# A ring of four upper tiles in the output projection, weights laid out like their buffers, and expert tiles requested at other points

## The edit

- The upper parts of `w_o` have a ring of four tiles instead of eight. Tile n of sixteen (k and the half of the columns together) is split once tile n-4 has been used. TensorE takes both token blocks for each tile, so x1 goes tile by tile; the end of x1 around the logits has another order (two tiles instead of four stand behind the first logits).
- VectorE splits only the first four tiles of `w_o` in the gate loop, the others after the merged activations, whose low part it makes before `merge(6)`.
- With the freed 1 MiB, tile 5 of expert 1 is requested at the end of gate block 5. Tiles 4 of expert 0 and 6 of expert 1 are requested one gate block sooner; tile 4 of expert 1 moves to the end of x1. Before, the requests were: two tiles at the last gate block, two behind it.
- The upper part of the low half of the expert biases lies in three other places.
- `w_in`, `w_uq`, `w_o_mla`, `w_o_conv`, `w_o`, the router's matrix and the biases lie in HBM as their buffers do in SBUF, each partition's part in one piece, and the gates by block of columns. The router's matrix is now asked for behind tile 6 of expert 0, and the biases in four requests instead of eight.

Its core (the rest is the same edit at the waits, views and uses of these buffers; a line of three dots marks what is left out):

```diff
-SPLIT = ((0, 0), (0, 1), (0, 3), (1, 1), (1, 2))
+SPLIT = ((0, 0), (0, 1), (0, 2), (0, 3), (1, 1), (1, 2), (1, 3))
...
-        w_gates = [view(W1, i * 4096, KT, 2, 2 * P) for i in range(KT // 2)]
+        w_gates = [view(W1, d * 2 * FF, KT, 2, P) for d in range(KT)]
...
-        w_o_up = view(W1_PARTS, 4 * 2 * FF, KT, 512)
+        w_o_up = view(W1_PARTS, 4 * 2 * FF, KT // 2, 512)
...
-        b_up = HT_PARTS[:, 0:1536]
+        b_up = [YB_PARTS[:, 0:512], YB_PARTS[:, 512:1024], OT_PARTS[:, 512:1024]]
...
-            wi = rows(w_in[0])
             for i in range(2):
-                sp.dma_start(w_a[:, 4 * i:4 * i + 4, :], wi[:, 4 * i:4 * i + 4, 0:A_COLS]).then_inc(wa_in[i], 16)
+                at = slice(4 * i * A_COLS, (4 * i + 4) * A_COLS)
+                sp.dma_start(WA[:, at], w_in_a[:, at]).then_inc(wa_in[i], 16)
...
             for i in range(2):
-                sp.dma_start(w_uc[:, 4 * i:4 * i + 4, :],
-                             wi[:, 4 * i:4 * i + 4, A_COLS:A_COLS + 2 * CW]).then_inc(uc_in[i], 16)
-            sp.dma_start(w_b, wi[:, :, A_COLS + 2 * CW:A_COLS + 3 * CW]).then_inc(b_in, 16)
+                at = slice(4096 * i, 4096 * i + 4096)
+                sp.dma_start(W2[:, at], w_in_uc[:, at]).then_inc(uc_in[i], 16)
+            sp.dma_start(WA[:, 5888:5888 + KT * CW], w_in_b).then_inc(b_in, 16)
...
             def load_gates(i):
-                for g in range(2):
-                    at = A_COLS + 3 * CW + g * D + i * 2 * P
-                    sp.dma_start(w_gates[i][:, :, g, :], wi[:, :, at:at + 2 * P]).then_inc(gates_in[i], 16)
+                sp.dma_start(W1[:, i * 4096:i * 4096 + 4096], w_in_gates[i]).then_inc(gates_in[i], 16)
...
                     sp.wait_ge(gate_mm, KT // 2)
                     for i in range(2):
-                        sp.dma_start(w_o_sb[i], rows(w_o[0])[:, :, 512 * i:512 * i + 512]).then_inc(wo_in[i], 16)
+                        sp.dma_start(W1[:, i * 4096:i * 4096 + 4096], w_o[i]).then_inc(wo_in[i], 16)
+                    sp.wait_ge(gate_mm, KT - 2)
+                    first_w1(1, 5, 1)
+                    sp.wait_ge(gate_mm, KT - 1)
+                    first_w1(0, 4, 1)
+                    first_w1(1, 6, 1)
                     sp.wait_ge(gate_mm, KT)
-                    first_w1(0, 4, 2)
-                    sp.wait_ge(w1_used[1], KT // 2)
-                    first_w1(1, 6, 2)
+                    first_w1(0, 5, 1)
+                    first_w1(1, 7, 1)
 
                     sp.wait_ge(y_mm, KT)
-                    sp.dma_start(rw_sb, rows(router_w[0])).then_inc(router_in, 16)
-                    for g in range(4):
-                        i, rows_g, landed = g % 2, slice(g * EXPERTS, (g + 1) * EXPERTS), b_in_up if g < 2 else b_in_low
-                        sp.dma_start(b1_sb[rows_g, :, :],
-                                     expert_b1[0].rearrange("e (s h n) -> e s h n", s=2, h=2)[:, :, i, :]).then_inc(landed, 16)
-                        sp.dma_start(b2_sb[rows_g, :],
-                                     expert_b2[0].rearrange("e (h n) -> e h n", h=2)[:, i, :]).then_inc(landed, 16)
                     first_w1(0, 6, 1)
+                    sp.dma_start(SM[:, 1536:1536 + KT * EXPERTS], router_w).then_inc(router_in, 16)
+                    for part, landed in ((UPS, b_in_up), (LOWS, b_in_low)):
+                        sp.dma_start(b_sb[part, 0:1024], expert_b1).then_inc(landed, 16)
+                        sp.dma_start(b_sb[part, 1024:1536], expert_b2).then_inc(landed, 16)
                     load_w2(0, 0)
...
                     sp.wait_ge(x1_half, 1)
                     first_w1(1, 2, 1)
-                    first_w1(1, 4, 1)
                     sp.wait_ge(x1_mm, 4)
                     first_w1(0, 3, 1)
                     first_w1(0, 7, 1)
                     first_w1(1, 3, 1)
-                    first_w1(1, 5, 1)
+                    first_w1(1, 4, 1)
...
-            def wo_upper(i, k, tiles):
+            def wo_upper(n, tiles=1):
+                i, k = divmod(n, KT)
                 act.wait_ge(wo_in[i], 16)
-                if i == 0:
+                if n == 0:
                     act.wait_ge(gate_mm, 3 * KT // 4)
-                elif k + tiles < KT:
-                    act.wait_ge(wo_used, k + tiles)
+                elif n - 4 == KT - 1:
+                    act.wait_ge(x1_mm, 2)
+                elif n - 4 == KT + 3:
+                    act.wait_ge(x1_half, 1)
                 else:
-                    act.wait_ge(x1_mm, 2)
-                upper(w_o_up[:, k:k + tiles, :], w_o_sb[i][:, k:k + tiles, :]).then_inc(wo_up_w, 1)
+                    act.wait_ge(wo_used, n - 3 - (n > KT + 3))
+                upper(w_o_up[:, n % 4:n % 4 + tiles, :], w_o_sb[i][:, k:k + tiles, :]).then_inc(wo_up_w, 1)
...
@@ -675,22 +675,23 @@
                     branches_upper(d + 1)
                 if d + 2 < KT:
                     gates_upper(d + 2)
-                if d in (KT - 3, KT - 2):
-                    wo_upper(0, 4 * (d - KT + 3), 4)
+                if d == KT - 3:
+                    wo_upper(0, 4)
             merged_upper(0, KT - 2)
             merged_upper(KT - 2, 1)
             merged_upper(KT - 1, 1)
+            for n in range(4, KT + 4):
+                wo_upper(n)
+            act.wait_ge(b_in_low, 32)
+            for part in range(3):
+                upper(b_up[part][LOWS, :], b_sb[LOWS, 512 * part:512 * part + 512]).then_inc(b_up_ready, 1)
+                wo_upper(KT + 4 + part)
+            wo_upper(2 * KT - 1)
             for i in range(2):
                 for t in range(TT):
-                    if (i, t) == (0, 1):
-                        for k in range(0, KT, 2):
-                            wo_upper(1, k, 2)
-                        act.wait_ge(gate_mm, KT)
-                        act.wait_ge(b_in_low, 64)
-                        upper(b_up[LOWS, :], b_sb[LOWS, :]).then_inc(b_up_ready, 1)
-                        act.wait_ge(b_in_up, 64)
...
+                    if (i, t) == (1, 1):
+                        act.wait_ge(b_in_up, 32)
                         upper(b_parts[UPS, :], b_sb[UPS, :]).then_inc(b_up_ready, 1)
...
-                        last.then_inc(x1_mm, 1)
+            def x1_tile(t, i, k):
+                n = KT * i + k
+                pe.wait_ge(wo_low_w, 1 if n < 4 else n - 2)
+                if t == 0 and i == 0:
+                    pe.wait_ge(merged_low_w, 1 if k < KT - 2 else k - KT + 4)
+                tokens = slice(t * P, (t + 1) * P)
+                last = in_parts(bank[4 + 2 * t + i][:, :], (merged_up[:, k, tokens], merged_low[:, k, tokens]), (w_o_up[:, n % 4, :], w_o_low[i][:, k, :]), k == 0, k == KT - 1)
+                if t == 0 and n == 0:
+                    last.then_inc(w2_used, KT)
+                if t == 0 and n == KT:
+                    last.then_inc(w1_used[1], KT // 4)
+                if t == 1 and n < KT + 3 and k < KT - 1:
+                    last.then_inc(wo_used, 1)
+                if t == 1 and n == KT + 3:
+                    last.then_inc(x1_half, 1)
+                if k == KT - 1:
+                    last.then_inc(x1_mm, 1)
...
-            x1_part(0, 0, range(KT))
-            x1_part(1, 0, range(KT))
-            x1_part(0, 1, range(KT))
+            for k in range(KT):
+                for t in range(TT):
+                    x1_tile(t, 0, k)
+            for k in range(KT // 2):
+                for t in range(TT):
+                    x1_tile(t, 1, k)
             x1_transposes(0, 0)
             x1_transposes(1, 0)
-            x1_part(1, 1, range(KT // 2))
+            for k in range(KT // 2, KT):
+                x1_tile(0, 1, k)
+            for k in range(KT // 2, KT - 2):
+                x1_tile(1, 1, k)
             x1_transposes(0, 1)
             pe.wait_ge(router_in, 16)
             logits(0)
-            x1_part(1, 1, range(KT // 2, KT))
+            for k in range(KT - 2, KT):
+                x1_tile(1, 1, k)
...
+            def wo_lower(n, tiles=1):
+                i, k = divmod(n, KT)
+                dve.wait_ge(wo_up_w, 1 if n == 0 else n - 2)
+                lower(w_o_low[i][:, k:k + tiles, :], w_o_sb[i][:, k:k + tiles, :], w_o_up[:, n % 4:n % 4 + tiles, :]).then_inc(wo_low_w, 1)
...
@@ -1429,13 +1432,15 @@
                     gates_lower(d + 2)
                 if d + 1 < KT:
                     branches_lower(d + 1)
-                merge(d)
-                if d in (KT - 3, KT - 2):
-                    wo_lower(0, 4 * (d - KT + 3), 4)
+                if d == KT - 3:
+                    wo_lower(0, 4)
                 if d == KT - 2:
                     merged_lower(0, KT - 2, 1)
+                merge(d)
             merged_lower(KT - 2, 1, 2)
             merged_lower(KT - 1, 1, 3)
+            for n in range(4, KT + 4):
+                wo_lower(n)
...
             x1_add(0, 0)
-            for k in range(0, KT, 2):
-                wo_lower(1, k, 2)
             x1_add(1, 0)
```

(90 more changed lines are left out.)

## The program it belongs to

```python
def layer(x):                               # x (256, 1024)
    proj = rms_norm(x) @ w_in               # (1024, 4000), split into
    c_q, c_kv, k_rope, u, C, B, g_a, g_b = split(proj)   # g_a, g_b: 1024 each
    y_a = MLA(c_q, c_kv, k_rope) @ w_o_mla
    y_b = (B * conv3(C * u)) @ w_o_conv
    x = x + (sigmoid(g_a) * y_a + sigmoid(g_b) * y_b) @ w_o      # the output projection
    h = rms_norm(x)
    top4 of h @ router_w + router_b, weights by softmax
    for each expert e, for its tokens:
        gate, up = split(h @ w1[e] + b1[e])                      # w1[e] (1024, 2048)
        ye = ((clip(up) + 1) * min(gate, 7) * sigmoid(1.702 * min(gate, 7))) @ w2[e] + b2[e]
    return x + weighted sum of the four ye
```

## The kernel as it stood

| what | value |
| --- | --- |
| measured time | 1106.11 us, median of 3 (1105.3 to 1107.27) |
| the profiled execution's own time, its span | 1106.07 us, 1104.2 us |
| TensorE busy (matmul) | 1033.5 us, 94% |
| VectorE, ScalarE busy | 325.4 us (29%), 151.2 us (14%) |
| read from HBM, mean rate over the span | 430.83 MB, 391 GB/s |
| DMA rate in the slices from 193 us on | 419 to 430 GB/s, last slice 266 |
| DMA rate in the seven slices before | 325, 284, 24, 208, 342, 141, 375 GB/s |
| TensorE's waits for expert weights (matmul groups) | 27.8 us for W2, 14.6 us for W1 |
| DMA packets; under 512 B, under 2 KB | 46620; 5217, 14466 |

### Profiler output for the unedited kernel

One profiled execution on the slowest core, in us unless ns is written; L12 is line 12 of the kernel. 1 busy time (PEld: TensorE's weight loads), 2 busy tenths in 40 slices (PEclk: granted clock), 3 DMA queues, 4 the chain that ended last, 5 costly groups with the idle time before them and its releaser, 6 DMA issues.

```text
span 1104.2 us, 13039 instructions
## 1 busy us (share of the span) xinstructions
PE 1033.5 (94%) x5176; PEld 488.3 (44%) x5176; DVE 325.4 (29%) x658; ACT 151.2 (14%) x253; POOL 16.0 (1%) x49
## 2 busy tenths in 40 slices
PE   9999999999999998989999999898989898989897
PEld 6888988433434343424343433242424242423332
DVE  4776565212121222121212121212122121312122
ACT  2366344100000000000000000000000000000000
POOL 1201000000000000000000000000000000000000
PEclk9999999999999999999999999999999999999999
DMA  8805939999999999999999999999999999999996
GB/s 325 284 24 208 342 141 375 424 428 427 427 429 427 428 428 429 430 428 419 429 429 428 428 428 430 429 427 429 429 427 428 429 429 430 427 429 429 427 427 266
DMA packets 46620, 432.25 MB, mean 391 GB/s; under 512 B 5217, under 2 KB 14466, under 8 KB 21378
## 3 DMA queue, kind: packets, MB, share of 16 engines
q1 hardware_dynamic: 46594, 431.90, 93.6%
HBM read 430.83 MB, written 1.05 MB: 391 GB/s over the span
## 4 chain that ended last, share of the span: by engine, by line
PE 71%; DMA 24%; DVE 3%; issue 1%; ACT 1%; SPq 0%; POOL 0%; POOLq 0%; ACTq 0%; DVEq 0%
PE bank L1069 27%; DMA W<-in_expert_w 21%; PE bank L1110 17%; PE bank L803 9%; PE bank L1031 5%; PE bank L1139 5%; DMA W1B<-in_expert_w 3%; PE bank L833 1%; PE bank L1079 1%; PE bank L779 1%; PE bank L949 1%; DVE OT L1540 1%; PE bank L934 1%; PE bank L759 1%; PE bank L791 1%
## 5 line engine op out<-in xcount | busy, mean ns | idle before, releaser
L1110 PE MATMUL bank<-W,W1B 128*64 128x512 f32 x976 | 221.4, 603 | 27.9 <-DMA W<-in_expert_w 27.8
L1069 PE MATMUL bank<-W1B,HT 128*64 128x512 f32 x1024 | 229.7, 597 | 14.6 <-DMA W1B<-in_expert_w 14.6
L1069 PE MATMUL bank<-W,HT 128*64 128x512 f32 x1024 | 226.8, 595 | 0.0
L1521 DVE TENSOR_SCALAR HT<-bank 128x512 f32<-128x512 f32 x32 | 22.1, 691 | 476.5 <-PE bank L1069 476.5
L1110 PEld LDWEIGHTS bank<-W,W1B 128*64 128x64 f32 x976 | 67.9, 138 | 169.2 <-issue 122.6
L1069 PEld LDWEIGHTS bank<-W1B,HT 128*64 128x64 f32 x1024 | 69.5, 137 | 157.1 <-issue 127.7
L1069 PEld LDWEIGHTS bank<-W,HT 128*64 128x64 f32 x1024 | 70.7, 137 | 137.7 <-issue 134.4
L1540 DVE COPY OT<-bank 64x512 f32<-64x512 f32 x32 | 21.9, 683 | 181.0 <-PE bank L1110 181.0
L1139 PE MATMUL bank<-OT,YB 128*128 128x512 f32 x128 | 58.7, 602 | 13.3 <-DVE OT L1540 13.3
L714 ACT ACTIVATE W1B<-bank 128x512 f32<-128x512 f32 x31 | 18.5, 597 | 311.0 <-PE bank L1079 311.0
L1031 PEld LDWEIGHTS bank<-W1B,H 128*128 128x128 f32 x480 | 54.7, 192 | 12.2 <-issue 12.2
(11 more groups left out here) (213 smaller groups left out, 756.8 us busy)
## 6 DMA issues: line engine op xcount, KB each, us to landing
W<-in_expert_w SPq DMA_DIRECT2D x123, 2048.0 KB, 24.4
W1B<-in_expert_w SPq DMA_DIRECT2D x62, 2048.0 KB, 29.7
W<-in_w_in SPq DMA_DIRECT2D x8, 1024.0 KB, 11.9
W1B<-in_expert_w SPq DMA_DIRECT2D x7, 1024.0 KB, 10.1
W<-in_w_in SPq DMA_DIRECT2D x2, 2048.0 KB, 17.3
W<-in_w_o SPq DMA_DIRECT2D x2, 2048.0 KB, 12.6
W<-in_expert_w SPq DMA_DIRECT2D x4, 1024.0 KB, 13.1
W1B<-in_w_in SPq DMA_DIRECT2D x1, 2048.0 KB, 25.4
```

The source lines that it names most:

```text
L1069: last = pe.matmul(dst[g * CH:(g + 1) * CH, :], xT[:, k, a * CH:(a + 1) * CH], w1_of[a][:, k, at:at + 512], start=False, stop=True, skip_g ...
L1110: last = pe.matmul((LAST_Y if tail else YP)[i * CH:(i + 1) * CH, :], (last_actT if tail else actT)[:, q, g * CH:(g + 1) * CH], src[:, k, 5 ...
L1521: dve.tensor_scalar(gate_sb, GATE[:, :], LIMIT, None, ALU.min).then_inc(gate_ready, 1)
```

## A guess before measuring

The prediction took the expert loop's DMA bytes as the bound, so the stream's lead at the loop's beginning counts: 1106.1 - 4.8 + 0.3 = 1101.6 us, range 1099.3 to 1104.2 us.

## Timing with the edit

Change in run time: -0.29%.

The changed kernel takes 1103.39 us (median of 14 runs, 1102.52 to 1106.10), the kernel before 1106.93 us in the same sessions (14 runs, 1105.30 to 1108.87). The ratio is 0.9971, 95% interval 0.9963 to 0.9980: 0.29% faster, or 3.5 us. The profiled execution took 1102.74 us with a span of 1100.7 us. The kernel before was 0.8 us slower in these sessions than the 1106.11 us that the prediction starts from, so its forecast of 4.5 us less is compared with 3.5 us.

The account below looks back on a forecast made before the run.

Parts of the forecast that it names:

- The idle stretch would be filled by three tiles: From 138 to 155 us the DMA queue idles; three 1.05 MB tiles moved there, 3.15 MB, are worth 7.3 us.
- The queue would be 10 us ahead, run dry before TensorE's first expert tile, and keep 4.8 us: Before the expert loop: 10 us ahead, old queue dry near 204 us, 4.8 us kept, the rest idle DMA.
- The next stream would start at 197.5 us and land from 199.2 us, 1.7 us later: At TensorE's first expert tile, before at 199.4 us: next stream starts at 197.5 us, lands from about 199.2 us.
- Smaller losses at 219 us: The request at 219.2 us comes 2 us sooner, with about 1.5 us left in the queue; perhaps 0.3 us lost.
- TensorE's lead of about 1.9 us (2.3 for the stall, less 0.4 for the later logits): Stall from 160.5 to 162.9 us goes, so x1 begins 2.3 us sooner; later first logits cost about 0.4 us.
- The router's matrix and the biases in whole pieces would give 3 us: From 165 to 175 us small pieces move only 293 GB/s; whole pieces should give back about 3 us.
- All of the lead would reach the end, but for those 0.3 us: From the expert loop to the end: 4.8 us of lead shortens the time, less 0.3 us lost at 219.2 us.
- The ring would not make TensorE wait: In x1, the opposing case: waits of 0.5 us on twelve tiles, x1 4 us later, about 1107.5 us; slower had 0.04.

## Review

### Why the prediction was right, and which terms it sized wrongly

The prediction gave 1101.6 us with a range of 1099.3 to 1104.2 us; measured are 1103.39 us, 3.5 us (0.29%) less than the kernel before. It had forecast 4.5 us less. Of the 1.8 us between forecast and time, 0.8 us are the kernel before, which took 1106.93 us beside the changed one and not 1106.11 us. In what follows, the lead of the stream at a time is what a kernel has moved by then beyond the kernel before, in MB divided by the loop's rate of 0.428 MB per us.

**The main cause.** The expert loop is a stream of weights at 428 GB/s, and the kernel ends sooner by most of what this stream leads when the loop begins. The change makes that lead possible in two ways. It sends three 1.05 MB tiles into a stretch in which the queue was idle (138 to 155 us), and it removes a stall of TensorE ahead of the output projection, so that the loop begins at 194.41 instead of 197.44 us. TensorE's start is what limits the gain, and runs show this in both directions: with its stall put back the kernel took 1106.61 us, the time before, and with a third of the products left out in 12 of the 32 tiles of the output projection it took 1100.92 us. With the tiles asked for late again it took 1105.92 us, but its loop also began 1.9 us later than the changed kernel's. That the bytes are needed is therefore read from the traces: with late tiles the queue was full at the start of the loop (424 GB/s from 190 to 210 us) and the lead did not grow there, 0.8 us at 190 us and 0.9 us at 210 us; and in the kernel before some 4.6 us of requested work still lay in the queue when TensorE's first tile let the next request go, so an earlier start alone would have found the queue busy.

**The idle stretch would be filled by three tiles: right.** It carries 3.17 MB now, and at 155 us the stream leads by 7.3 us.

**The queue would be 10 us ahead, run dry before TensorE's first expert tile, and keep 4.8 us: the limit and the size right, the way there not.** The lead is never above 8.1 us (at 175 to 180 us). It is 7.0 us at 190 us and 4.8 us at 210 us. The prediction put the loss mostly before the end of the output projection. There the hole at 185 to 187 us (238 GB/s) cost 0.9 us; more was lost behind it, 1.2 us from 196 to 200 us (293 GB/s) and 0.9 us from 200 to 205 us (347 GB/s). The request behind the first tile waits on SyncE until TensorE has used that tile, at 196.38 us. The Trainium skill says in "DMA: Bandwidth & Descriptors", section "Anatomy of one DMA — SWDGE (gpsimd) path", that DMA engines do not wait on semaphores, since any such wait is taken by the issuing sequencer before dispatch. The trace of SyncE's queue agrees: the request is issued at 196.38 us, 1.97 us behind the start of the first tile's products at 194.41 us. So a request that stands behind a wait is no lead at all.

**The next stream would start at 197.5 us and land from 199.2 us, 1.7 us later: both terms missed, and the misses cancel.** It starts at 196.38 us. Of what is requested from there on, 4.62 MB have landed by 210 us, 10.8 us of the loop's rate, as if it had landed from 199.2 us. The restart thus costs 2.8 us. The requests behind the first two, of 1.05 MB together, wait for TensorE's next tiles and come from 201.47 us on. In the three other kernels with 4.7 to 6.4 us of lead the restart cost 2.8 to 3.2 us by the same sum, and with the stall put back 2.9 us.

**Smaller losses at 219 us: wrong by 0.3 us.** The prediction took off 0.3 us for a queue nearly empty there. At 215 to 220 us the engines are at 423 GB/s with a share of 0.99, and the request comes at 216.15 us, 3.04 us sooner, not 2.

**TensorE's lead of about 1.9 us (2.3 for the stall, less 0.4 for the later logits): too small, measured 3.03 us.** The stall itself was 2.44 us and is gone. Another 0.4 us come from the very start, where the first products began at 9.94 instead of 10.34 us. That start isn't a gift of the layouts: with all of them but the gates' as before it was 9.94 us too, and with the new ones but late tiles it was 10.24 us. What sets it is open, and it may be a matter of the single execution. The output projection gives 0.3 us more: it runs its first 24 tiles in 16.3 instead of 16.6 us. The later logits cost not 0.4 but under 0.1 us: TensorE's lead is 3.10 us behind those 24 tiles (176.44 against 179.54 us) and 3.03 us at the first expert.

**The router's matrix and the biases in whole pieces would give 3 us: mis-sized.** This term was sized by reading the whole deficit of that stretch (293 instead of 428 GB/s over 10 us) as the price of small pieces. With the pieces small again the kernel took 1103.39 us, exactly the same, and the three windows from 160 to 175 us moved only 0.23 MB less, 0.5 us, which is within what kernels with the same pieces differ by. From 165 to 175 us the changed kernel moves 345 GB/s, but from 165 to 170 us only 264 GB/s at a DMA share of 1.07. The two slowest windows of 1 us in it, of the changed kernel:

```profile
165.00:166.00 1.00, 1.00 (x6) 0.84 (x5) 0.64 (x1) 0.35 (x1) 0.00 (x0) 1.00 1.09 221
166.00:167.00 1.00, 1.00 (x7) 0.81 (x6) 0.69 (x1) 0.28 (x1) 0.00 (x0) 1.00 1.08 238
```

The biases go to 64 partitions at a time. The Trainium skill, "SBUF — State Buffer", section "Door 1: The DMA port swizzle", says that partitions 0 to 63 reach only 8 of the 16 ports, no more than 0 to 31 do, for about 218 GB/s at best. The trace agrees as far as it goes: 221 and 238 GB/s in these two windows, and with requests of 32 partitions a mean of 246 GB/s from 165 to 170 us, where requests of 64 had 264. But another kernel with requests of 32 partitions had 293 GB/s there, and no run separated the ports from other causes. The step that failed is the cause assumed for a low rate, not the rate itself.

**All of the lead would reach the end, but for those 0.3 us: too large by about 1.3 us.** Of 4.8 us of lead at 210 us, 3.5 us are in the time. In the traces the lead is still 4.8 us at 475 us; it is 4.4 us at 480 us, 4.1 us at 530 us and 4.0 us at 1080 us. The first 0.4 us are lost from 475 to 480 us (390 GB/s), ahead of the request at 477.03 us. The next loss stands at 508 us. The issues and the windows around it, first of the changed kernel, then the windows of the kernel before:

```profile
481.15 2.10 SPq L344 DMA_DIRECT2D W1B<-in_expert_w  x4
507.81 3.74 SPq L356 DMA_DIRECT2D W<-in_expert_w  x2
```

```profile
505.00:508.00 3.00, 3.00 (x18) 1.00 (x14) 0.58 (x4) 0.00 (x0) 0.00 (x0) 1.00 1.00 426
508.00:511.00 3.00, 3.00 (x17) 0.76 (x11) 0.00 (x0) 0.00 (x0) 0.00 (x0) 1.00 0.87 262
```

```profile
512.00:515.00 3.00, 3.00 (x15) 1.01 (x12) 0.17 (x1) 0.17 (x1) 0.00 (x0) 1.00 0.95 360
```

In the middle of the loop the order of the requests switches once. A W2 tile is then asked for at 507.81 us, over 24 us after the four requests before it, and the queue has run dry: 262 GB/s for 3 us, a loss of (428 - 262) x 3 / 428 = 1.2 us. In the kernel before, the same request stands at 511.56 us and the hole is 360 GB/s for 3 us, 0.5 us. The hole goes with the request: in the kernel with late tiles the request stands at 510.97 us and the stretch from 510 to 514 us has 344 GB/s, in the one with all layouts but the gates' as before the request stands at 507.25 us and the second from 507 us has 229 GB/s. TensorE's lead there was 3.75 us and the stream's was 4.4 us, so the smaller limited once more. This is read from the traces; no run changed that place.

The traces also differ there in TensorE's clock, which may be part of the loss; no run separated it. At 471.6 us its products start after a wait of 3.9 us for a W2 tile, and the granted clock is then 0.50 from 473 to 475 us, the lower of its two levels (1.2 and 2.4 GHz); these 32 products take 8.81 us, where 32 such products take 7.02 us at 504 us. The kernel before has the same fall, behind a wait of 3.6 us. In the traces with the constants as before and with all layouts but the gates' as before the clock stayed at 1.00 there. They lost nothing from 475 to 480 us, their requests came at 507.05 and 507.25 us, and their leads are 4.6 and 4.4 us at 1080 us. Their medians, 1103.39 and 1102.81 us, don't tell this from the spread between executions.

The rest, about 0.5 us, is lost after 1080 us: the last big load took 30.96 us, in the kernel before 30.16 us, and in the five other changed kernels 30.9 to 31.3 us. Why the old kernel's was shorter is open.

**The ring would not make TensorE wait: right.** The chain of waits runs from 153.97 us through 22.48 us of matmuls with nothing between.

The mechanism was right: the lead is set by the request that waits for TensorE's first expert tile, and the surplus is wasted. That its size, 4.8 us, was hit to a tenth is luck. The 3 us too much for the constants went into a lead that was wasted anyway, and TensorE's start was taken 1.1 us too late while the restart of the queue was taken 1.1 us too short. What moved the saving off the forecast is the loss between 210 us and the end, of which the prediction had none but its 0.3 us.

### What to carry to other kernels

A prefetch into an idle stretch is worth only what the next wait leaves of it. Before it is counted, find the request at which the queue will next run dry and the engine that it waits for. The gain is the smaller of two: the bytes sent ahead, and what the old queue still held at that request plus what that engine gains, less the restart of the dry queue. Here these were 4.6, 3.0 and 2.8 us. Putting back a stall of 2.8 us on TensorE, far from any DMA, cost 3.2 us, no less than the 2.5 us that asking late for the tiles cost.

A DMA rate below the steady one doesn't say what makes it low. Larger pieces cut the packets by 29% here. The part that could be put back, from 32957 to 39164 packets, gave no time (1102.81 against 1103.39 us); the gates' part is not shown.

### What the runs showed of the hardware

A DMA share of 1.0 isn't the full rate. From 165 to 170 us the 16 engines of the changed kernel were busy for 1.07 of their time at 264 GB/s, in the loop (210 to 490 us) for 1.01 at 427 GB/s. Biases in larger pieces into 64 partitions moved with the rest at 264, 226 and 256 GB/s in three kernels in that stretch, smaller ones into 32 partitions at 246 and 293 GB/s in two.

In the first pairs of the expert loop TensorE sets the pace, although the DMA engines are never idle: from 200 to 400 us it waits for no load in either kernel. Nearly every request of the changed kernel from 196 to 346 us comes 3.0 us sooner than its counterpart (one 2.6, one 2.9 us), with the stream 4.7 to 5.0 us ahead from 210 us on. Only later do the requests drift towards the stream's lead: 3.15 us sooner from 372 to 400 us, 4.0 us from 422 us on, 3.7 us from 477 us on and 4.4 us at 1053 us. So a lead of the stream can stay unseen in TensorE's times for 200 us and still be real.
